# Input projection of a streaming-encoder trunk: token-major columns in three pairs of 512, weights loaded by depth halves

## The chip, the cores and the metric

The kernel runs on one core of a Trainium2 chip. The metric is the device time of one execution in microseconds (us). Before the change three runs took 3122.59, 3122.59 and 3126.39 us.

## The reference

One layer is computed on a sequence of 1024 tokens of width 1024, in float32: a modulated RMS norm, an input projection, three groups of heads (stick-breaking attention, sliding-window attention, gated linear attention), an output projection, and then a retrieval of experts (PEER). The change touches the input projection alone.

```python
h = rms_norm(x, g_norm_mix[l]) * (1.0 + scale1) + shift1
proj = h @ w_in                       # (1024 x 1024) @ (1024 x 2832)
(sb_q, sb_k, sb_v, swa_q, swa_k, swa_v,
 gla_q, gla_k, gla_v, gla_g, gla_lr) = jnp.split(proj, offsets, axis=-1)
```

## The kernel before

The kernel is a sequence of stages, each a block of instructions on the five engines with its own semaphores; a stage starts on every engine when the one before is over on all. `project_in` is the second stage. Its input is the normed `h`, kept transposed in SBUF as a high part `hi` and a low part `lo` (tiles `h_hi`, `h_lo`), each of 8 slices (`KD`) of 128 depth by 1024 tokens. A product of float32 numbers is made of three passes: high by high, low of `h` by high of the weights, high of `h` by low of the weights.

The work is a list, `jobs`, of 16 jobs. Job 0 (`lr`) makes 16 columns, jobs 1 to 8 (`fm`) make 128 columns each with the features on the partitions, and jobs 9 to 15 (`tm`) make 256 columns each (`TMW`) with the tokens on the partitions: for each of 8 tiles of 128 tokens, 24 matmuls of 256 columns over the 8 depth slices, 16 that need the high part of the weights (`w_in_hi`) and then 8 that need the low part (`w_in_lo`). The `tm` jobs are what changes.

Each engine walks the same list in its own order:

- SyncE loads the weights of job n into `raw[n % 2]` (tile `w_in_raw`) when the low part of job n - 2 is made.
- ScalarE makes the high part in `whi[n % 2]`, when job n - 2 is done, and copies the results of the `lr` and `fm` jobs out of PSUM.
- VectorE makes the low part in `wlo`, of which there is one buffer, by a subtraction at L509. It waits for `done`, which TensorE raises at the last matmul of each job, since `wlo` is free only then. Behind it in the program stands the copy of job n - 1 out of PSUM into `tm` (L379), and, in the early jobs, other work of the gates.
- TensorE waits for the high part, for the half of PSUM that it needs (`evacuated`), and at the first tile for the low part (`lo_ready`).

PSUM is one tile `out` (in the trace `w_in_out`) of two halves of four banks. A `tm` job fills one half, two tiles of tokens to a bank, and the next job fills the other one while the first is copied. The order on each engine is written out by hand, in these loops.

Of the kernel before, what the change touches and what calls it, by code (L numbers as in the profile page):

```python
# [21 lines left out]
P = 128  # L22
T = 1024
NT = T // P
D = 1024
KD = D // P
HALF = 512
# [6 lines left out]
RANK = 16  # L34
# [6 lines left out]
NFM = 8  # L41
TMW = 256
NTM = 7
# [276 lines left out]
def project_in(nc, k, d, hi, lo, fm, tm, wide_row):  # L320

    with ExitStack() as ctx:
        sb, ps, sem = allocators(nc, ctx)
        raw = sb("w_in_raw", [P, 2, KD * TMW])
        whi = sb("w_in_hi", [P, 2, KD * TMW], F32R)
        wlo = sb("w_in_lo", [P, KD * TMW], F32R)
        out = ps("w_in_out", [P, 2, 2048])
# [17 lines left out]
        def tiles(a):  # L345
            return a.rearrange("p (t c) -> p t c", c=P)
# [3 lines left out]
        ada_used, row_ready, row_taken, vec, act_vec = map(sem, (  # L350
            "late_w_used", "late_row_ready", "late_row_taken", "late_vec", "gl_act_vec"))
        w_arrived = [sem("w_in_arrived0"), sem("w_in_arrived1")]
        hi_ready, lo_ready, done, evacuated, gate_in, pre_ready, pre_taken, capped, soft_ready, cum_ready, e_ready, \
            q_scaled, k_scaled = map(
                sem, ("w_in_hi_ready", "w_in_lo_ready", "w_in_done", "w_in_evacuated", "gl_gate_in", "gl_pre_ready",
                      "gl_pre_taken", "gl_capped", "gl_soft_ready", "gl_cum_ready", "gl_e_ready", "gl_q_scaled",
                      "gl_k_scaled"))

        jobs = [("lr", 0, RANK)] + [("fm", j, P) for j in range(NFM)] + [("tm", j, TMW) for j in range(NTM)]

        def source(kind, j):
            if kind == "lr":
                return d["w_in_lr"]
            return d["w_in_fm" if kind == "fm" else "w_in_tm"][j]

        def evacuate(eng, n, who):

            kind, j, wide = jobs[n]
            if (kind == "tm") != bool(who):
                return  # L370
            eng.wait_ge(done, n + 1)
            if kind == "fm":
                nc.scalar.activation(fm[:, j], out[:, n % 2, 0:T], ACT.Copy).then_inc(evacuated, 1)
            elif kind == "lr":
                nc.scalar.activation(lr, tiles(out[0:RANK, n % 2, 0:T]), ACT.Copy).then_inc(evacuated, 1)
            else:
                if j == 0:
                    eng.wait_ge(evacuated, n)
                nc.vector.tensor_copy(tm[:, :, j * TMW:(j + 1) * TMW],  # L379
                                      out[:, n % 2].rearrange("p (t c) -> p t c", t=NT)).then_inc(evacuated, 1)  # L380

        with nc.Block(no_gpsimd_drain=True) as block:
            @block.sync
            def _(sp):
                def load_late(i):
                    m, h = late[i]
                    for kk in range(KD):
                        n = KD * i + kk
                        if n >= BUFS:
                            sp.wait_ge(ada_used, n - BUFS + 1)  # L390
                        src = d["w_ada"][kk * P:(kk + 1) * P, m * D + h * HALF:m * D + (h + 1) * HALF]
                        sp.dma_start(ada[n % BUFS], src).then_inc(ada_in[n % BUFS], 16)

                for n, (kind, j, wide) in enumerate(jobs):
                    if n >= 2:
                        sp.wait_ge(lo_ready, n - 1)
                    if kind == "tm":
                        sp.wait_ge(ada_used, LAST)
                    sp.dma_start(raw[:, n % 2, 0:KD * wide], source(kind, j)).then_inc(w_arrived[n % 2], 16)
                    if n == 1:  # L400
                        for dst, name in ((wa, "w_gla_a"), (ba, "b_gla_col"), (fresh, "chunk_fresh")):
                            src = d[name][:, 0:P] if dst is fresh else d[name]
                            sp.dma_start(dst, src).then_inc(gate_in, 16)
                    if 1 <= n <= len(late):
                        load_late(n - 1)

            @block.scalar
            def _(act):
                def logs(g):

                    act.wait_ge(capped, g + 1)
                    s.link(nc.scalar.activation(soft[g], soft[g], ACT.Exp))
                    nc.scalar.activation(soft[g], soft[g], ACT.Ln, bias=1.0).then_inc(soft_ready, 1)

                def exponentials(g):
                    act.wait_ge(cum_ready, g + 1)
                    nc.scalar.activation(soft[g], cum[g], ACT.Exp, scale=1.0 / TAU).then_inc(e_ready, 1)
                    nc.scalar.activation(pre[g], cum[g], ACT.Exp, scale=-1.0 / TAU).then_inc(e_ready, 1)
                    ends = cum[g].rearrange("p t (n c) -> p t n c", c=CHUNK)[:, :, :, CHUNK - 1]
                    nc.scalar.activation(decay[:, g].rearrange("p (t n) -> p t n", t=NT), ends, ACT.Exp,  # L420
                                         scale=1.0 / TAU).then_inc(e_ready, 1)

                s = Steps(act, act_vec)
                load_exp_and_ln(nc)
                for n, (kind, j, wide) in enumerate(jobs):
                    act.wait_ge(w_arrived[n % 2], 16 * (n // 2 + 1))
                    if n >= 2:
                        act.wait_ge(done, n - 1)
                    nc.scalar.activation(whi[:, n % 2, 0:KD * wide], raw[:, n % 2, 0:KD * wide],
                                         ACT.Copy).then_inc(hi_ready, 1)  # L430
                    if n >= 1:
                        evacuate(act, n - 1, 0)
                    for g in range(2):
                        if n == LOG_AT:
                            logs(g)
                        if n == EXP_AT:
                            if g == 0:
                                act.wait_ge(row_ready, len(late))
                            exponentials(g)
                evacuate(act, len(jobs) - 1, 0)  # L440

            @block.vector
            def _(dve):
# [61 lines left out]
                for n, (kind, j, wide) in enumerate(jobs):  # L505
                    dve.wait_ge(hi_ready, n + 1)
                    if n >= 1:
                        dve.wait_ge(done, n)
                    nc.vector.tensor_tensor(wlo[:, 0:KD * wide], raw[:, n % 2, 0:KD * wide],  # L509
                                            whi[:, n % 2, 0:KD * wide].bitcast(F32), ALU.subtract).then_inc(lo_ready, 1)  # L510
                    if n >= 1:
                        evacuate(dve, n - 1, 1)
                    if 2 <= n < len(late) + 2:
                        take(n - 2)
                    if n < len(late):
                        accumulate(n)
                    if n in (ADD_AT, ADD_AT + 1):
                        add_bias(n - ADD_AT)
                    for g in range(2):
                        if n == SCAN_AT:  # L520
                            accumulate_logs(g)
                        if n == SCALE_AT:
                            scale_q_and_k(g)
                    if n == SCALE_AT:
                        dve.wait_ge(q_scaled, 2)
                        dve.wait_ge(k_scaled, 2)
                evacuate(dve, len(jobs) - 1, 1)

            @block.tensor
            def _(pe):  # L530
# [26 lines left out]
                for n, (kind, j, wide) in enumerate(jobs):  # L557
                    if n in (ADD_AT, ADD_AT + 1):
                        gate_rows(n - ADD_AT)
                    pe.wait_ge(hi_ready, n + 1)  # L560
                    if kind == "tm":
                        pe.wait_ge(row_taken, min(n - 2, len(late)))
                        pe.wait_ge(pre_taken, 4)
                    if n >= 2:
                        pe.wait_ge(evacuated, n - 1)
                    wh = whi[:, n % 2, 0:KD * wide].rearrange("p (k c) -> p k c", k=KD)
                    wl = wlo[:, 0:KD * wide].rearrange("p (k c) -> p k c", k=KD)
                    if kind == "tm":
                        for t in range(NT):
                            at = slice(t * P, (t + 1) * P)  # L570
                            low_weights_last = [(hi, wh), (lo, wh)] * KD + [(hi, wl)] * KD
                            for i, (a, b) in enumerate(low_weights_last):
                                if t == 0 and i == 2 * KD:
                                    pe.wait_ge(lo_ready, n + 1)
                                kk = i // 2 if i < 2 * KD else i - 2 * KD
                                mm = nc.tensor.matmul(out[:, n % 2, t * TMW:(t + 1) * TMW], a[:, kk, at], b[:, kk],
                                                      start=i == 0, stop=i == 3 * KD - 1)
                    else:
                        for s in range(2):
# [1825 lines left out]
```

## Time and profile before

| | before |
|---|---|
| runs | 3122.59, 3122.59, 3126.39 us; median 3122.59 |
| profiled execution: its time, its span | 3123.38 us, 3121.6 us |
| TensorE busy | 2973.5 us (95%), 13920 matmuls |
| VectorE, ScalarE, GpSimd busy | 76%, 49%, 58% |
| mean granted TensorE clock | 0.97 |
| token-major jobs of `project_in` | 185.7 to 353.1 us of the span |

The granted clock is the share of full speed that TensorE was given; 1.00 is 2.4 GHz and 0.50 is 1.2 GHz. A matmul row of the trace lasts longer than the step to the next one, since matmuls are pipelined and their ends are modelled: pace is read from starts.

### The profile page before, as it was taken

The page shows a single profiled execution, that of the slowest core. Times are in us where ns is not written, and L with a number is a line of the kernel's source. Part 1 is how long each engine was busy: PE and PEld are TensorE (multiplying, and loading weights), DVE is VectorE, ACT ScalarE, POOL GpSimd, SP SyncE. Part 2 cuts the span into 40 slices and gives each one's busy share as a digit, 9 for nine tenths or more (in the row PEclk, how much of TensorE's full clock was granted, in tenths as well). Part 3 has the DMA queues.
Part 4 walks back from the last instruction along what each step waited for, and adds up shares of the span by engine and source line. Part 5 has one row for each costly group of instructions (what it writes and reads, how often), then busy time and mean ns, then how long its engine had stood idle before and what let it go on. Part 6 is the DMA issues. An engine that isn't in the chain of part 4 may idle for free. (4 is left out here: it accounts for less than half of the span.)

```text
span 3121.6 us, 46621 instructions
## 1 busy us (share of the span) xinstructions
PE 2973.5 (95%) x13920; PEld 2428.8 (78%) x13920; DVE 2371.6 (76%) x4992; ACT 1531.9 (49%) x2186; POOL 1814.5 (58%) x1714
## 2 busy tenths in 40 slices
PE   6999879997999999999989999999999999999996
PEld 3799755676888888777777888888888888888885
DVE  4632355463567878888743999999999999999999
ACT  3210054422233322222223777777777777777775
POOL 2000224513056778777764777777777777777773
PEclk7999888998999999999999999999999999999998
DMA  5621426022433333432435988899988888888897
GB/s 200 209 96 41 170 75 231 1 95 90 135 112 109 110 115 115 128 98 84 139 122 180 325 312 312 317 320 324 318 312 313 315 316 315 311 309 313 316 314 252
DMA packets 242837, 645.57 MB, mean 207 GB/s; under 512 B 54688, under 2 KB 55984, under 8 KB 240816
## 3 DMA queue, kind: packets, MB, share of 16 engines
q1 hardware_dynamic: 135088, 371.12, 33.5%
q0 software_dynamic: 107648, 273.25, 26.2%
q8 instruction: 46, 0.75, 0.1%
q14 instruction: 55, 0.45, 0.0%
HBM read 568.46 MB, written 75.76 MB: 206 GB/s over the span
## 5 line engine op out<-in xcount | busy, mean ns | idle before, releaser
L2109 ACT ACTIVATE ex_prod<-ex_ring,ex_present 128x512 f32<-128x512 f32 x1024 | 694.1, 687 | 287.7 <-DVE total L2192 282.7
L2192 DVE TENSOR_TENSOR total<-total,ex_prod 128x512 f32<-128x512 f32 x1016 | 670.4, 681 | 22.1 <-ACT ex_prod L2109 22.0
L1665 POOL DMA_INDIRECT gate_scratch<-ro_dense_gate,ro_dense_place x512 | 578.5, 1130 | 181.1 <-issue 154.9
L2028 POOL DMA_INDIRECT ex_ring<-peer_v_dram,sp_row x512 | 544.0, 1063 | 195.6 <-issue 127.8
L2023 POOL DMA_INDIRECT ex_pick<-act_scratch,sp_place x512 | 492.3, 962 | 185.7 <-issue 155.9
L2058 PE MATMUL ex_dots<-h_hi_b,px_uhi 128*128 128x512 f32 x1024 | 399.4, 390 | 3.4 <-PEq L1621 3.4
L1495 PE MATMUL ra_dots<-h_hi_a,px_uhi 128*128 128x512 f32 x1024 | 400.9, 392 | 0.0
L2058 PE MATMUL ex_dots<-h_lo_b,px_uhi 128*128 128x512 f32 x1024 | 399.3, 390 | 0.0
L1495 PE MATMUL ra_dots<-h_lo_a,px_uhi 128*128 128x512 f32 x1024 | 399.3, 390 | 0.0
L1484 DVE SCALAR_TENSOR_TENSOR px_ulo<-px_uhi,px_u 128x512 fp32r<-128x512 f32 x256 | 174.5, 724 | 233.5 <-ACT px_uhi L1477 230.2
L1507 ACT ACTIVATE ra_act<-ra_dots 128x512 f32<-128x512 f32 x128 | 76.8, 600 | 511.9 <-PE ra_dots L1499 511.9
L2068 PE MATMUL ex_y<-ex_vhi,ex_whi 128*128 128x512 f32 x768 | 299.5, 390 | 2.7 <-DVE total L2161 2.5
L2068 PE MATMUL ex_y<-ex_vhi,ex_wlo 128*128 128x512 f32 x768 | 298.8, 389 | 0.0
L2068 PE MATMUL ex_y<-ex_vlo,ex_whi 128*128 128x512 f32 x768 | 298.8, 389 | 0.0
L1499 PE MATMUL ra_dots<-h_hi_a,px_ulo 128*128 128x512 f32 x1024 | 260.5, 397 | 27.3 <-DVE px_ulo L1484 27.3
L2161 DVE TENSOR_TENSOR total<-total,ex_y 128x512 f32<-128x512 f32 x378 | 257.8, 682 | 0.0
L2061 PE MATMUL ex_dots<-h_hi_b,px_ulo 128*128 128x512 f32 x1024 | 252.9, 389 | 0.0
L1499 PEld LDWEIGHTS ra_dots<-h_hi_a,px_ulo 128*128 128x128 f32 x1024 | 195.5, 192 | 71.9 <-DVE px_ulo L1484 31.1
L2058 PEld LDWEIGHTS ex_dots<-h_hi_b,px_uhi 128*128 128x128 f32 x1024 | 192.8, 188 | 43.9 <-issue 3.8
L1495 PEld LDWEIGHTS ra_dots<-h_hi_a,px_uhi 128*128 128x128 f32 x1024 | 193.3, 189 | 40.0
L1495 PEld LDWEIGHTS ra_dots<-h_lo_a,px_uhi 128*128 128x128 f32 x1024 | 193.0, 189 | 39.8
L2058 PEld LDWEIGHTS ex_dots<-h_lo_b,px_uhi 128*128 128x128 f32 x1024 | 192.7, 188 | 40.1
(286 smaller groups left out, 5602.6 us busy)
## 6 DMA issues: line engine op xcount, KB each, us to landing
px_u<-peer_u_dram SPq DMA_DIRECT2D x256, 512.0 KB, 5.5
px_v<-peer_v_dram SPq DMA_DIRECT2D x128, 512.0 KB, 7.2
gate_scratch<-clear_zeros SPq DMA_DIRECT2D x16, 2048.0 KB, 18.8
act_scratch<-ra_act SPq DMA_DIRECT2D x128, 256.0 KB, 2.1
ex_g<-gate_scratch SPq DMA_DIRECT2D x128, 256.0 KB
w_in_raw<-w_ada_dram SPq DMA_DIRECT2D x64, 256.0 KB, 4.0
w_ada_half<-w_ada_dram SPq DMA_DIRECT2D x4, 2048.0 KB, 13.9
ro_raw<-w_peer_q_dram SPq DMA_DIRECT2D x8, 1024.0 KB, 5.4
```

The costliest lines, as they stand in the source:

```text
L1484: last = self.nc.vector.scalar_tensor_tensor(self.ulo[:, c, kk], self.uhi[:, c, kk].bitcast(F32), -1.0, self.u[:, c, kk], ALU.mult, ALU.add)
L1495: self.nc.tensor.matmul(self.ps[:, c], self.uhi[:, c, kk], b[:, kk], start=kk == 0 and b is self.hi, stop=False)
L1499: mm = self.nc.tensor.matmul(self.ps[:, c], self.ulo[:, c, kk], self.hi[:, kk], start=False, stop=kk == KD - 1)
L1665: nc.gpsimd.indirect_dma_start(elements, bass.IndirectOffsetOnAxis(ap=places[:, i:i + 1], axis=0), dense_gate[:, t, q:q + 1], None).then_i ...
L2023: nc.gpsimd.indirect_dma_start(weights[:, i:i + 1], None, places, bass.IndirectOffsetOnAxis(ap=picks[:, i:i + 1], axis=0)).then_inc(pick_i ...
L2028: nc.gpsimd.indirect_dma_start(ring[:, i], None, rows, bass.IndirectOffsetOnAxis(ap=which[:, RING * s + i:RING * s + i + 1], axis=0)).then ...
L2058: nc.tensor.matmul(dots[:, c], uhi[:, c, kk], b[:, kk], start=kk == 0 and b is hi, stop=False)
L2061: mm = nc.tensor.matmul(dots[:, c], ulo[:, c, kk], hi[:, kk], start=False, stop=kk == KD - 1)
L2068: mm = nc.tensor.matmul(dst, w[:, b, c, t * P:(t + 1) * P], x[:, b, c, half * HALF:(half + 1) * HALF], start=opens and c == 0 and w is whi ...
L2109: nc.scalar.activation(prod[:, h], ring[:, i, h * HALF:(h + 1) * HALF], ACT.Copy, scale=present[:, b, i:i + 1]).then_inc(prod_ready, 1)
L2161: nc.vector.tensor_tensor(dst, dst, y[:, n % 2], ALU.add).then_inc(y_added, 1)
L2192: nc.vector.tensor_tensor(total[:, t, at], total[:, t, at], prod[:, h], ALU.add).then_inc(row_added, 1)
```

## The change

The first six `tm` blocks of columns become three pairs, so that a matmul makes 512 columns in place of 256. A pair is two jobs of kind `pair`: the first holds both blocks' weights of the lower four depth slices, the second those of the upper four. A pair uses all eight banks of PSUM, one for each tile of 128 tokens, which stay open over both jobs. In each job TensorE goes over all eight tiles with the high part of the weights (64 matmuls) and then over all eight with the low part (32 matmuls); `turns` has tiles 4 to 7 ahead of 0 to 3. Each tile of the second job raises `tile_done` when it is closed, the last one `done`. VectorE copies each bank by itself (512 columns), eight copies a pair, and the next pair's first matmul to a bank waits for its copy. The seventh block stays a job of kind `tm` and uses the half of PSUM with tiles 4 to 7.

```diff
--- before.py
+++ after.py
...
+        tile_done = sem("w_in_tile_done")
...
-        jobs = [("lr", 0, RANK)] + [("fm", j, P) for j in range(NFM)] + [("tm", j, TMW) for j in range(NTM)]
+        PAIRS = NTM // 2
+        jobs = [("lr", 0, RANK)] + [("fm", j, P) for j in range(NFM)] \
+            + [("pair", j, TMW) for j in range(2 * PAIRS)] + [("tm", NTM - 1, TMW)]
+        ACT_JOBS = NFM + 1
+        assert NTM == 2 * PAIRS + 1 and jobs[ACT_JOBS][0] == "pair"
+        turns = list(range(NT // 2, NT)) + list(range(NT // 2))
+
+        def bank(t):
+            return out[:, t // 4, t % 4 * HALF:(t % 4 + 1) * HALF]
...
+            if kind == "pair":
+                return d["w_in_tm"][j // 2 * 2:j // 2 * 2 + 2][:, :, j % 2 * KD // 2 * TMW:(j % 2 + 1) * KD // 2 * TMW] \
+                    .rearrange("j p c -> p j c")
...
+        def evacuate_dve(n):
+
+            kind, j, wide = jobs[n]
+            if kind == "pair" and j % 2:
+                if j == 1:
+                    nc.vector.wait_ge(evacuated, ACT_JOBS)
+                for i, t in enumerate(turns):
+                    if i < NT - 1:
+                        nc.vector.wait_ge(tile_done, (NT - 1) * (j // 2) + i + 1)
+                    else:
+                        nc.vector.wait_ge(done, n + 1)
+                    nc.vector.tensor_copy(tm[:, t, j // 2 * HALF:(j // 2 + 1) * HALF], bank(t)).then_inc(evacuated, 1)
+            elif kind == "tm":
+                nc.vector.wait_ge(done, n + 1)
                 nc.vector.tensor_copy(tm[:, :, j * TMW:(j + 1) * TMW],
-                                      out[:, n % 2].rearrange("p (t c) -> p t c", t=NT)).then_inc(evacuated, 1)
+                                      out[:, 1].rearrange("p (t c) -> p t c", t=NT)).then_inc(evacuated, 1)
...
-                    if kind == "tm":
+                    if n >= ACT_JOBS:
                         sp.wait_ge(ada_used, LAST)
-                    sp.dma_start(raw[:, n % 2, 0:KD * wide], source(kind, j)).then_inc(w_arrived[n % 2], 16)
+                    dst = raw[:, n % 2, 0:KD * wide]
+                    if kind == "pair":
+                        dst = dst.rearrange("p (j c) -> p j c", j=2)
+                    sp.dma_start(dst, source(kind, j)).then_inc(w_arrived[n % 2], 16)
...
                     nc.vector.tensor_tensor(wlo[:, 0:KD * wide], raw[:, n % 2, 0:KD * wide],
                                             whi[:, n % 2, 0:KD * wide].bitcast(F32), ALU.subtract).then_inc(lo_ready, 1)
                     if n >= 1:
-                        evacuate(dve, n - 1, 1)
+                        evacuate_dve(n - 1)
...
-                    if kind == "tm":
-                        pe.wait_ge(row_taken, min(n - 2, len(late)))
+                    if n == ACT_JOBS:
                         pe.wait_ge(pre_taken, 4)
-                    if n >= 2:
+                    if 2 <= n <= ACT_JOBS:
                         pe.wait_ge(evacuated, n - 1)
+                    if kind == "pair":
+                        wh = whi[:, n % 2].rearrange("p (j k c) -> p k j c", j=2, c=TMW)
+                        wl = wlo[:].rearrange("p (j k c) -> p k j c", j=2, c=TMW)
+                        low_half, last_half = KD // 2 * (j % 2), j % 2 == 1
+                        for i, t in enumerate(turns):
+                            at = slice(t * P, (t + 1) * P)
+                            if n == ACT_JOBS and t == NT - 1:
+                                pe.wait_ge(row_taken, len(late) - 1)
+                            if n == ACT_JOBS and t == 0:
+                                pe.wait_ge(evacuated, ACT_JOBS)
+                                pe.wait_ge(row_taken, len(late))
+                            if j and not last_half:
+                                pe.wait_ge(evacuated, ACT_JOBS + NT * (j // 2 - 1) + i + 1)
+                            for kk in range(KD // 2):
+                                for a in (hi, lo):
+                                    nc.tensor.matmul(bank(t), a[:, low_half + kk, at], wh[:, kk],
+                                                     start=not last_half and kk == 0 and a is hi, stop=False)
+                        pe.wait_ge(lo_ready, n + 1)
+                        for i, t in enumerate(turns):
+                            at = slice(t * P, (t + 1) * P)
+                            for kk in range(KD // 2):
+                                mm = nc.tensor.matmul(bank(t), hi[:, low_half + kk, at], wl[:, kk], start=False,
+                                                      stop=last_half and kk == KD // 2 - 1)
+                            if i == NT - 1:
+                                mm.then_inc(done, 1)
+                            elif last_half:
+                                mm.then_inc(tile_done, 1)
+                        continue
                     wh = whi[:, n % 2, 0:KD * wide].rearrange("p (k c) -> p k c", k=KD)
                     wl = wlo[:, 0:KD * wide].rearrange("p (k c) -> p k c", k=KD)
                     if kind == "tm":
+                        pe.wait_ge(evacuated, ACT_JOBS + NT * PAIRS - NT // 2)
                         for t in range(NT):
                             at = slice(t * P, (t + 1) * P)
                             low_weights_last = [(hi, wh), (lo, wh)] * KD + [(hi, wl)] * KD
@@ -573,7 +626,7 @@
                                 if t == 0 and i == 2 * KD:
                                     pe.wait_ge(lo_ready, n + 1)
                                 kk = i // 2 if i < 2 * KD else i - 2 * KD
-                                mm = nc.tensor.matmul(out[:, n % 2, t * TMW:(t + 1) * TMW], a[:, kk, at], b[:, kk],
+                                mm = nc.tensor.matmul(out[:, 1, t * TMW:(t + 1) * TMW], a[:, kk, at], b[:, kk],
                                                       start=i == 0, stop=i == 3 * KD - 1)```

What this does to the order of VectorE stands in two pieces of its program, with what each row waits for. The line of the subtraction (`w_in_lo`) is L509 before and L534 after. Before, from the second of the `tm` jobs:

```order
147 L509 TENSOR_TENSOR w_in_lo<-w_in_raw,w_in_hi 128x2048 [waits w_in_done,w_in_hi_ready]
148 L379 COPY tm<-w_in_out 128x8x256 [waits w_in_evacuated,w_in_done]
149 L509 TENSOR_TENSOR w_in_lo<-w_in_raw,w_in_hi 128x2048 [waits w_in_done,w_in_hi_ready]
150 L379 COPY tm<-w_in_out 128x8x256 [waits w_in_done]
151 L502 SCALAR_TENSOR_TENSOR fm<-fm,tm 128x1024 [waits gl_e_ready]
```

After, from the same place to the second pair's copies:

```order
147 L534 TENSOR_TENSOR w_in_lo<-w_in_raw,w_in_hi 128x2048 [waits w_in_done,w_in_hi_ready] x2
148 L399 COPY tm<-w_in_out 128x512 [waits w_in_tile_done,w_in_evacuated]
149 L399 COPY tm<-w_in_out 128x512 [waits w_in_tile_done] x6
150 L399 COPY tm<-w_in_out 128x512 [waits w_in_done]
151 L527 SCALAR_TENSOR_TENSOR fm<-fm,tm 128x1024 [waits gl_e_ready]
152 L528 TENSOR_TENSOR fm<-fm,tm 128x1024
153 L527 SCALAR_TENSOR_TENSOR fm<-fm,tm 128x1024 [waits gl_e_ready]
154 L528 TENSOR_TENSOR fm<-fm,tm 128x1024
155 L534 TENSOR_TENSOR w_in_lo<-w_in_raw,w_in_hi 128x2048 [waits w_in_hi_ready,w_in_done,gl_k_scaled,gl_q_scaled]
156 L534 TENSOR_TENSOR w_in_lo<-w_in_raw,w_in_hi 128x2048 [waits w_in_done,w_in_hi_ready]
157 L399 COPY tm<-w_in_out 128x512 [waits w_in_tile_done] x7
158 L399 COPY tm<-w_in_out 128x512 [waits w_in_done]
```

Where each subtraction had one copy behind it, two subtractions now stand together and then eight copies; the second of the two subtractions is that of the next pair's first job, and it stands ahead of the copies of the pair before.

On TensorE the piece is the start of a job. Before, the last matmuls of one `tm` job and the first of the next, which goes to the other half of PSUM:

```order
492 L576 MATMUL w_in_out<-w_in_hi,h_lo 128x256
493 L576 MATMUL w_in_out<-w_in_lo,h_hi 128x256 x8
494 L576 MATMUL w_in_out<-w_in_hi,h_hi 128x256 [waits gl_pre_taken,w_in_evacuated,late_row_taken,w_in_hi_ready]
495 L576 MATMUL w_in_out<-w_in_hi,h_lo 128x256
496 L576 MATMUL w_in_out<-w_in_hi,h_hi 128x256
```

After, the end of the first pair and the start of the second, each of whose tiles goes to a bank that the first pair used:

```order
487 L611 MATMUL w_in_out<-w_in_lo,h_hi 128x512 [waits w_in_lo_ready]
488 L611 MATMUL w_in_out<-w_in_lo,h_hi 128x512 x31
489 L605 MATMUL w_in_out<-w_in_hi,h_hi 128x512 [waits w_in_evacuated,w_in_hi_ready]
490 L605 MATMUL w_in_out<-w_in_hi,h_lo 128x512
491 L605 MATMUL w_in_out<-w_in_hi,h_hi 128x512
492 L605 MATMUL w_in_out<-w_in_hi,h_lo 128x512
493 L605 MATMUL w_in_out<-w_in_hi,h_hi 128x512
494 L605 MATMUL w_in_out<-w_in_hi,h_lo 128x512
495 L605 MATMUL w_in_out<-w_in_hi,h_hi 128x512
496 L605 MATMUL w_in_out<-w_in_hi,h_lo 128x512
497 L605 MATMUL w_in_out<-w_in_hi,h_hi 128x512 [waits w_in_evacuated]
```

The wait for the low part has moved behind 64 matmuls, and the wait for `evacuated` stands at each tile of a pair's first job.

## Rows read from the trace of the kernel before

**Rows 1.** The page: busy time of the engines, and the chain that ended last, by engine.

```profile
PE 2973.5 (95%) x13920; PEld 2428.8 (78%) x13920; DVE 2371.6 (76%) x4992; ACT 1531.9 (49%) x2186; POOL 1814.5 (58%) x1714
...
PE 44%; DVE 1%; issue 1%; ACT 0%; ACTq 0%; DVEq 0%
```

**Rows 2.** Windows, token-major jobs: length, busy PE, PEld, DVE, ACT, POOL, clock, DMA.

```profile
185.70:353.10 167.40, 163.22 (x1345) 161.58 (x1343) 41.38 (x36) 16.67 (x13) 0.00 (x0) 1.00 0.09 32
```

**Rows 3.** Timeline, the stage's end: start, length, engine, line, operation.

```profile
353.12 2.29 DVE L379 COPY tm<-w_in_out 128x2048 f32<-128x2048 f32 x1 [19.27 <-PE w_in_out L576]
...
355.81 2.99 DVE L1138 TENSOR_TENSOR gl_kdecayed<-fm,wide_row 128x1024 f32<-128x1024 f32 x2 [0.39 <-PEq L382]
```

**Rows 4.** Timeline, TensorE, the first `tm` job's first and sixteenth matmul.

```profile
185.71 0.28 PE L576 MATMUL w_in_out<-w_in_hi,h_hi 128*128 128x256 f32 x1
...
187.51 0.28 PE L576 MATMUL w_in_out<-w_in_hi,h_lo 128*128 128x256 f32 x1
```

**Rows 5.** Timeline, the start of the second `tm` job, TensorE and VectorE.

```profile
208.59 1.12 PE L576 MATMUL w_in_out<-w_in_lo,h_hi 128*128 128x256 f32 x8
...
209.82 2.29 DVE L509 TENSOR_TENSOR w_in_lo<-w_in_raw,w_in_hi 128x2048 fp32r<-128x2048 f32 x1 [13.89 <-PE w_in_out L576]
212.03 2.28 DVE L379 COPY tm<-w_in_out 128x2048 f32<-128x2048 f32 x1
...
212.16 0.51 PE L576 MATMUL w_in_out<-w_in_lo,h_hi 128*128 128x256 f32 x2 [0.54 <-DVE w_in_lo L509]
```

**Rows 6.** Timeline, matmuls of 512 columns, a `fm` job and a later stage.

```profile
180.69 0.40 PE L585 MATMUL w_in_out<-h_hi,w_in_hi 128*128 128x512 f32 x1
...
183.90 0.39 PE L585 MATMUL w_in_out<-h_hi,w_in_lo 128*128 128x512 f32 x1
...
1369.09 0.39 PE L1495 MATMUL ra_dots<-h_hi_a,px_uhi 128*128 128x512 f32 x1
...
1372.48 0.39 PE L1495 MATMUL ra_dots<-h_lo_a,px_uhi 128*128 128x512 f32 x1
```

**Rows 7.** Instructions of `w_in_out`: moving operand in one run, in four.

```profile
L539 PE MATMUL w_in_out<-wide_row,neg_ones x8: 590/590/591, 92.4 to 132.5; 128*128 128x512 f32 x8
...
L554 PE MATMUL w_in_out<-tm x8: 587/587/692, 110.6 to 125.9; 16*128 16x512 f32 x8
```

**Rows 8.** Copies of 512 columns from PSUM by shape; VectorE rows back to back.

```profile
L714 DVE COPY mix_out<-sb_out 128x512 f32<-128x512 f32 x4 | 2.7, 684 | 7.3 <-PE sb_out L670 7.3
...
3086.75 0.68 DVE L2161 TENSOR_TENSOR total<-total,ex_y 128x512 f32<-128x512 f32 x1
3087.35 1.28 DVE L2192 TENSOR_TENSOR total<-total,ex_prod 128x512 f32<-128x512 f32 x2
```

**Rows 9.** Timeline, TensorE, first matmuls after a stall; idle time in brackets.

```profile
1367.14 2.11 PE L1499 MATMUL ra_dots<-h_hi_a,px_ulo 128*128 128x512 f32 x8 [2.92 <-DVE px_ulo L1484]
...
1377.61 3.78 PE L1499 MATMUL ra_dots<-h_hi_a,px_ulo 128*128 128x512 f32 x8 [4.74 <-DVE px_ulo L1484]
...
1471.42 3.58 PE L1499 MATMUL ra_dots<-h_hi_a,px_ulo 128*128 128x512 f32 x8 [4.59 <-DVE px_ulo L1484]
...
1519.48 3.67 PE L1499 MATMUL ra_dots<-h_hi_a,px_ulo 128*128 128x512 f32 x8 [2.64 <-DVE px_ulo L1484]
...
1696.50 0.47 PE L2058 MATMUL ex_dots<-h_hi_b,px_uhi 128*128 128x512 f32 x1 [3.36 <-PEq L1621]
```

**Rows 10.** Windows of half a microsecond at two of these stalls' ends.

```profile
1471.50:1472.00 0.50, 0.50 (x2) 0.40 (x3) 0.50 (x5) 0.00 (x0) 0.50 (x1) 0.68 0.00 0
...
1519.50:1520.00 0.50, 0.50 (x1) 0.48 (x2) 0.50 (x2) 0.00 (x0) 0.50 (x1) 0.50 0.01 0
```

**Rows 11.** Timeline, TensorE, matmuls behind the stall before L2058.

```profile
1697.52 0.63 PE L2058 MATMUL ex_dots<-h_lo_b,px_uhi 128*128 128x512 f32 x1
...
1699.65 0.63 PE L2058 MATMUL ex_dots<-h_hi_b,px_uhi 128*128 128x512 f32 x1
```

**Rows 12.** Instructions of `w_in_raw` from 170 to 300 us: its loads.

```profile
DMA to landing us min/median/max: 4.7/4.8/4.9
```

More of the change, by code:

```diff
@@ L363, in source, with evacuate_act @@
                 return d["w_in_lr"]
+            if kind == "pair":
+                return d["w_in_tm"][j // 2 * 2:j // 2 * 2 + 2][:, :, j % 2 * KD // 2 * TMW:(j % 2 + 1) * KD // 2 * TMW] \
+                    .rearrange("j p c -> p j c")
             return d["w_in_fm" if kind == "fm" else "w_in_tm"][j]
-        def evacuate(eng, n, who):
+        def evacuate_act(n):
             kind, j, wide = jobs[n]
-            if (kind == "tm") != bool(who):
-                return
-            eng.wait_ge(done, n + 1)
             if kind == "fm":
+                nc.scalar.wait_ge(done, n + 1)
                 nc.scalar.activation(fm[:, j], out[:, n % 2, 0:T], ACT.Copy).then_inc(evacuated, 1)
             elif kind == "lr":
+                nc.scalar.wait_ge(done, n + 1)
                 nc.scalar.activation(lr, tiles(out[0:RANK, n % 2, 0:T]), ACT.Copy).then_inc(evacuated, 1)
-            else:
-                if j == 0:
-                    eng.wait_ge(evacuated, n)
+        def evacuate_dve(n):
[11 more added lines that the diff above has]
+                nc.vector.wait_ge(done, n + 1)
                 nc.vector.tensor_copy(tm[:, :, j * TMW:(j + 1) * TMW],
-                                      out[:, n % 2].rearrange("p (t c) -> p t c", t=NT)).then_inc(evacuated, 1)
+                                      out[:, 1].rearrange("p (t c) -> p t c", t=NT)).then_inc(evacuated, 1)
         with nc.Block(no_gpsimd_drain=True) as block:
@@ L431, in _ @@
                     if n >= 1:
-                        evacuate(act, n - 1, 0)
+                        evacuate_act(n - 1)
                     for g in range(2):
@@ L439, in _ @@
                             exponentials(g)
-                evacuate(act, len(jobs) - 1, 0)
             @block.vector
@@ L526, in _ @@
                         dve.wait_ge(k_scaled, 2)
-                evacuate(dve, len(jobs) - 1, 1)
+                evacuate_dve(len(jobs) - 1)
             @block.tensor
```

## The prediction

> **What bounds the kernel now.** I read the page first: TensorE is busy 95% of the span, and of what the chain that ended last covers (the last stage) TensorE's work is 44% of the span and nothing else over 1% [rows 1]. So the end is set by the stages one after another, and a change in an early stage moves it by what that stage gains or loses. Then I cut the trace by windows. The token-major jobs of `project_in` fill the stretch from 185.70 to 353.10; VectorE is busy for 41 us of those 167, ScalarE for 17, and the granted clock is full (1.00, which is 2.4 GHz) [rows 2]. After them, the timeline shows that nothing of the next stage begins before the last copy out of PSUM is through: the copy runs from 353.12 for 2.29, VectorE's first work for the next stage starts at 355.81 [rows 3]. What this stretch takes is therefore passed on whole.
>
> Inside it, the timeline of TensorE shows what sets the pace. The first and the sixteenth matmul of 256 columns start at 185.71 and 187.51: 15 steps of 0.120 us [rows 4]. 7 jobs of 192 are 1344 matmuls, 1344 x 0.120 = 161.3 us. The stretch from the first matmul (185.71) to the end of the last one's step is 167.2 us (VectorE's last copy starts at 353.12, 0.39 after the last matmul's start as at 209.43 and 209.82, so its step ends near 352.9) [rows 3, 5]. The other 5.9 us are the seven job starts. At one of them the weights' low part is started at 209.82, the copy follows at 212.03, and TensorE, which had only 16 matmuls that don't need the low part, goes on at 212.16 after 0.54 us of idleness, with a first step that is 0.1 longer [rows 5]. That is some 0.8 us at each of seven.
>
> **The change part by part.**
>
> *Wider matmuls.* 1152 matmuls of 256 columns become 576 of 512; 192 of 256 stay in the last job. No 512-column form with these operands exists before, but others with the same kinds do: 15 steps from 1369.09 to 1372.48 are 0.226 us each, and 14 steps of `project_in`'s own feature-major jobs, from 180.69 to 183.90, are 0.229 [rows 6]. I take the first, with one more digit 0.2267, since the longer run of rows behind it is steady. Two narrow steps are 0.240, so 0.0133 is saved per wide matmul: 576 x 0.0133 = **-7.7 us**. By 0.229 it would be -6.3. The moving operand now comes in two runs of 256, 4 KB apart. Whether that costs anything is bounded from the other side by 0.240 (all of the saving gone) and by this pair: a matmul of 512 columns whose moving operand is in four separate runs took 587 ns, one from a single run 590 [rows 7]. The second is nearest, so I take nothing for it.
> The Trainium skill, "TensorE: Matmul & The Clock Gate", section "Back-to-back issue gap", gives a stream of matmuls a fixed cost of about 2.5 ns each beyond its columns. By that the wide form would save only 576 x 2.5 ns = 1.4 us, an estimate from that page, and the sum below would come out 6.3 us higher. The trace disagrees: 2 x 0.120 - 0.227 is 13 ns.
>
> *The low part of the weights.* In a pair job TensorE has 64 high-part matmuls (14.5 us) ahead of the first that needs the low part, which is ready some 2.7 us after the job's start (209.82 + 2.29 against 209.43), so the 0.8 us is gone at six jobs. At the last job TensorE starts later than the low part is ready (below), so it is gone there too: **-5.9 us**.
>
> *The copies.* This is the part that costs. All eight PSUM banks belong to one pair, so the next pair can't begin a bank until its copy is done. The diff gives each tile a semaphore of its own, but VectorE's order says when the copies run: the low part of the next job stands ahead of the eight copies, and it waits for `done`, the end of the whole job before. When the copies begin, every tile has long been closed; `tile_done` makes nothing earlier. Queued behind this subtraction are the eight copies, and TensorE waits for the first of them. From the start X of the pair's last matmul: it ends at X + 0.39 [rows 6], VectorE starts 0.11 later (matmuls end at 209.71, subtraction 209.82) [rows 5], hands over to the copy after 2.21 (209.82 to 212.03) [rows 5], a copy of 512 columns takes 0.68 [rows 8], and TensorE goes on 0.06 later. That is X + 3.45, where the next matmul would have started at X + 0.23; with 0.1 for the longer first step, **3.3 us**, of which the trace will show about 3.05 as idle. It happens after pair 0 and after pair 1: 2 x 3.3 = 6.6. Later banks don't wait: copies follow each other each 0.60 us (3086.75 to 3087.35) [rows 8], a bank's eight matmuls take 1.8. The last job needs the four banks of one half, so three copies more: 3.3 + 3 x 0.60 = 5.1, idle about 4.85. Together **+11.8 us**.
>
> *The clock.* A stall of this length can cost more than itself. In the stage at L1499 the same loop stalls at full clock: after 2.92 us of idleness its eight matmuls take 2.11; after 4.74, 4.59 and 2.64 us they take 3.78, 3.58 and 3.67 [rows 9]. The windows show the granted clock on its way to 0.50 (1.2 GHz) in the half microsecond from 1471.5 and at 0.50 from 1519.5, just as work resumed [rows 10]. At the low level steps are 0.426 us (1697.52 to 1699.65, five) [rows 11]; a fall costs 3.67 - 2.11 = 1.6 us when it lasts for eight matmuls, and 12 x 0.2 = 2.4 us if for twelve. Of the stalls between 2.6 and 3.4 us here, two were followed by a fall (2.64, and the 3.36 before L2058, whose matmuls soon stand 0.43 apart) and one was not (2.92); both above 4.5 were [rows 9, 11]. I charge the pair boundaries 2/3 x 1.6 each and the last one 1.9 (3.4 us of 256-column work at half speed): 2.1 + 1.9 = **+4.0 us**, bounds 0 and 7.
> The Trainium skill, same page, section "Part 1: The HAM clock gate", calls the clock's bookkeeping free-running: it does not start with the program. The stalls of 2.64 and 2.92 us with opposite outcomes agree.
>
> *What is hidden.* Each weight load now has two runs of 4 KB per partition. It is issued a job ahead and this stretch's loads land at most 4.9 us after their issue, against jobs of 22 [rows 12]. The first pair waits for the last late row and for ScalarE's last copy only at its fifth bank, 32 matmuls or 7.3 us in; that copy is one instruction of an idle ScalarE, so nothing. VectorE's extra work (24 copies of 0.60 = 14.4 us in place of six of 2.2 = 13.2) lies beside TensorE except where counted. ScalarE's part doesn't change.
>
> **Sum.** -7.7 - 5.9 + 11.8 + 4.0 = +2.2 us. The profiled execution took 3123.38 (span 3121.6 and 1.8 around it), which is 0.8 above the runs' median of 3122.59 and inside their spread. Against its own time the sum is 3125.6, against the median 3124.8; I forecast **3125**. A measurement of this kernel can tell about 0.2%, 6.2 us, from no change, so this is no change.
>
> **The rivals.**
> 1. *The clock stays up* at all or nearly all three stalls: 3125.6 - 4.0, about 3121.6. For it: the stall of 2.92. Against: the four others in the same rows. The verdict would be the same. Chance 0.14.
> 2. *The copies are hidden* as tiles close, so that TensorE never waits: -7.7 - 5.9 = -13.6, 3109.8, faster by 0.4%. For it: a semaphore per tile. Against: VectorE's order, in which the subtraction that waits for the whole job stands first. It would decide if that subtraction did not wait, and I see nothing that lifts the wait. Chance 0.03.
> 3. *The moving operand in two runs is slower*, or the wide form gives nothing: at 0.240 a step the saving of 7.7 is gone, +9.9, about 3133, slower by 0.3%. It decides from 0.234 a step on (+2.2 + 576 x 0.007 = +6.2). For it: no row has just this operand. Against: the pair 587 and 590. Chance 0.07.
> 4. *Everything at its dear end*: the clock falls at all three stalls and stays down for twelve matmuls each time (+7 in place of +4), and the wide steps are the 0.229 of [rows 6] (+1.3): 3129.9, and slower by 0.2% with any half microsecond on top. For it: one mechanism, the clock, holds most of it, and it has done so once above. Against: it must do so three times. Chance 0.06.
> The forecast itself (3121 to 3129) has 0.70.
>
> **Numbers.** Faster holds rival 2 and the far end of rival 1: 0.06. Slower holds rival 3, most of rival 4: 0.12. The rest, 0.82, is within 0.2%. The range reaches from rival 1 to rival 4, with a little on either side because the three runs of before alone spread over 3.8 us: 3119 to 3131.
>
> **What would show it.** In the profile after: 512-column steps of 0.227 within a pair; a chain of waits in which TensorE waits for VectorE's first copy twice with 3.0 to 3.1 us and once, before the last job, with about 4.9; no wait for the low part; the granted clock at 0.50 for 3 to 5 us behind most of these; the stretch 1 to 4 us longer than 167. Wrong would be: idle times under 1 us at the pair boundaries (the copies hidden), steps of 0.24, or a new wait on a load.

## The result, and the profile after

The changed kernel takes 3128.26 us (median of 22 runs, 3121.95 to 3132.15) against 3122.19 before (22 runs, 3117.04 to 3126.39). The ratio is 1.002 with a 95% interval of 1.0014 to 1.0026: slower by 6.1 us, 4.4 to 8.1. The forecast was 3125, and no change that can be told from none as the likeliest verdict; the time lies inside the range of 3119 to 3131, on its dear side. The prediction took 6.2 us as the least that can be told; with 22 runs of each kernel the 6.1 us are clear of none.

The windows over the token-major stretch (length, busy PE, PEld, DVE, ACT and POOL, granted clock, DMA) answer to [rows 2]. First the profiled execution of the changed kernel:

```profile
186.20:356.60 170.40, 159.17 (x769) 134.83 (x767) 42.53 (x54) 16.68 (x13) 0.00 (x0) 0.96 0.09 31
```

The same in two further profiles of it:

```profile
185.10:357.40 172.30, 161.03 (x769) 136.27 (x767) 42.53 (x54) 16.67 (x13) 0.00 (x0) 0.95 0.10 31
```

```profile
185.00:357.30 172.30, 161.05 (x769) 136.21 (x767) 42.52 (x54) 16.67 (x13) 0.00 (x0) 0.95 0.10 31
```

TensorE's work has shrunk (163.2 us busy in [rows 2], 159 to 161 now, part of it at half clock), and yet the stretch is 3.0, 4.9 and 4.9 us longer than 167.4: the clock is no longer full and TensorE is idle for 11.2 us of the stretch (3.15, 3.15 and 4.94). The timeline of the first boundary between pairs, which answers to [rows 5], shows where:

```profile
226.80 3.11 PE L611 MATMUL w_in_out<-w_in_lo,h_hi 128*128 128x512 f32 x13
...
230.01 2.29 DVE L534 TENSOR_TENSOR w_in_lo<-w_in_raw,w_in_hi 128x2048 fp32r<-128x2048 f32 x1 [19.47 <-PE w_in_out L611]
232.22 4.27 DVE L399 COPY tm<-w_in_out 128x512 f32<-128x512 f32 x7
233.05 0.65 PE L605 MATMUL w_in_out<-w_in_hi,h_hi 128*128 128x512 f32 x1 [3.15 <-DVE tm L399]
233.50 0.63 PE L605 MATMUL w_in_out<-w_in_hi,h_lo 128*128 128x512 f32 x1
233.93 0.63 PE L605 MATMUL w_in_out<-w_in_hi,h_hi 128*128 128x512 f32 x1
```

The pair's last matmul ends at 229.91. VectorE is free all that time (19.47 us of idleness), begins the subtraction at 230.01 and only then the copies; TensorE starts 3.15 us after it stopped, and its steps are 0.43, not 0.227. Ahead of the last job it is the same with three more copies:

```profile
326.78 2.29 DVE L534 TENSOR_TENSOR w_in_lo<-w_in_raw,w_in_hi 128x2048 fp32r<-128x2048 f32 x1 [19.47 <-PE w_in_out L611]
328.99 4.87 DVE L399 COPY tm<-w_in_out 128x512 f32<-128x512 f32 x8
331.61 0.55 PE L629 MATMUL w_in_out<-w_in_hi,h_hi 128*128 128x256 f32 x1 [4.94 <-DVE tm L399]
```

Windows of 1 us behind the three stalls show the granted clock (the third figure from the end) at the low level or on its way to it; 0.50 is 1.2 GHz:

```profile
233.00:234.00 1.00, 0.95 (x3) 0.79 (x4) 1.00 (x2) 0.00 (x0) 0.00 (x0) 0.59 0.57 115
281.00:282.00 1.00, 0.43 (x1) 0.46 (x2) 1.00 (x3) 0.00 (x0) 0.00 (x0) 0.50 0.47 74
331.00:332.00 1.00, 0.39 (x2) 0.42 (x3) 1.00 (x3) 0.00 (x0) 0.00 (x0) 0.50 0.00 0
```

The page of the changed kernel has TensorE busy for as long as before, with 576 matmuls less:

```profile
PE 2972.5 (95%) x13344; PEld 2405.7 (77%) x13344; DVE 2374.6 (76%) x5010; ACT 1531.4 (49%) x2186; POOL 1801.2 (58%) x1714
```

### The profile page after: what moved, and what is told of

It reads as the page before. It is cut to its first block and busy times, and to the rows that moved or that the text cites. A ratio compares the mean times of both kernels' runs of the same rounds, so it can differ in the third digit from the quotient of the medians.

```text
span 3128.9 us, 45478 instructions
## 1 busy us (share of the span) xinstructions
PE 2972.5 (95%) x13344; PEld 2405.7 (77%) x13344; DVE 2374.6 (76%) x5010; ACT 1531.4 (49%) x2186; POOL 1801.2 (58%) x1714
## 5 line engine op out<-in xcount | busy, mean ns | idle before, releaser
L1718 POOL DMA_INDIRECT gate_scratch<-ro_dense_gate,ro_dense_place x512 | 568.1, 1109 | 195.2 <-issue 154.6
```

What stands on the lines that cost most here:

```text
L1718: nc.gpsimd.indirect_dma_start(elements, bass.IndirectOffsetOnAxis(ap=places[:, i:i + 1], axis=0), dense_gate[:, t, q:q + 1], None).then_i ...
```

## The experiments

My theory: wide matmuls and the late wait for the low part gain 13.6 us, and three stalls behind VectorE's subtraction, with the clock that they cost, take 16 and more back. Its rival after the result: part of the 6.1 us lies outside the projection. Times are medians; "stretch" is from the first token-major matmul to the last copy's start, 167.4 before, and "routing" the time from the first matmul of L1694 to the first of L2058 (lines of before), 945.9 in the profile before.

**Copies first.** On VectorE the pair's copies move ahead of the next job's subtraction.

```diff
                     if n >= 1:
+                        evacuate_dve(n - 1)
                         dve.wait_ge(done, n)
                     nc.vector.tensor_tensor(wlo[...], raw[...], whi[...], ALU.subtract).then_inc(lo_ready, 1)
-                    if n >= 1:
-                        evacuate_dve(n - 1)
```

> The changed kernel with one move: on VectorE the eight copies of a pair stand ahead of the subtraction that makes the next job's low part. My theory (the price of the change is the three stalls behind that subtraction and the clock that they cost, 11.8 + 4.5 us; what is gained, 13.6 us, is real): no stall of TensorE at a pair's start, clock 1.00 through the stretch, stretch 167.4 - 13.6 = 153.8 us, 3122.2 - 13.6 = about 3108.6 us, ratio 0.9956. Rival (some 3 us of the loss sit outside the projection and come with the new program whatever the stalls do): stretch 153.8 us as well, but 3111.6 us, ratio 0.9966.

Measured: 3111.08 us, ratio 0.9962 (0.9948 to 0.9976). The windows over its stretch, and its timeline at the first boundary:

```profile
184.70:339.80 155.10, 153.97 (x769) 131.14 (x767) 44.51 (x55) 16.69 (x13) 0.00 (x0) 1.00 0.11 34
```

```profile
227.48 0.69 DVE L399 COPY tm<-w_in_out 128x512 f32<-128x512 f32 x1 [0.22 <-PE w_in_out L610]
228.38 0.69 DVE L399 COPY tm<-w_in_out 128x512 f32<-128x512 f32 x1 [0.21 <-PE w_in_out L610]
...
228.99 2.28 DVE L535 TENSOR_TENSOR w_in_lo<-w_in_raw,w_in_hi 128x2048 fp32r<-128x2048 f32 x1
```

```profile
228.19 0.39 PE L604 MATMUL w_in_out<-w_in_hi,h_hi 128*128 128x512 f32 x1
...
230.91 0.39 PE L604 MATMUL w_in_out<-w_in_hi,h_hi 128*128 128x512 f32 x1
```

The last two rows are the next pair's first matmul and its thirteenth: twelve steps of 0.227 us, as the prediction has them. Now each copy does follow its tile's close. The stretch is 155.1 and the clock full; the 1.3 us above 153.8 are one wait that I had overlooked, for the low part at the last job (1.07 us idle), which without the long stall is no longer covered. So the stalls and their clock are what turned the change's gain into a loss. The total, 10.5 us under before by the medians of this comparison (the ratio gives 11.9), doesn't tell the two theories apart: 0.9956 and 0.9966 both lie in the interval.

**Narrow matmuls.** Each 512-column matmul of the pair jobs becomes two of 256, on `wh[:, kk, half]`.

```diff
                                 for a in (hi, lo):
-                                    nc.tensor.matmul(bank(t), a[:, low_half + kk, at], wh[:, kk], ...)
+                                    for half in range(2):
+                                        nc.tensor.matmul(bank(t)[:, half * TMW:(half + 1) * TMW],
+                                                         a[:, low_half + kk, at], wh[:, kk, half], ...)
                         ...                               # the low part's loop likewise
```

> The changed kernel with each matmul of 512 columns issued as two of 256, all else alike. My theory: steps of 0.120 us, so 576 x 0.0133 = 7.7 us more than the changed kernel, 3128.3 + 7.7 = 3136 us, ratio to before 1.0044; the stalls of 3.15, 3.15 and 4.94 us stay. Rival (the wide form in two runs gives nothing): the same time as the changed kernel, 1.002.

Measured: 3134.64 us, ratio 1.0038 (1.0024 to 1.0052), 6.4 us over the changed kernel's median. Its stretch:

```profile
186.30:364.00 177.70, 166.41 (x1345) 165.68 (x1343) 42.55 (x55) 16.66 (x13) 0.00 (x0) 0.97 0.09 30
```

177.7 is 7.3 us over the first profile of the changed kernel, against 7.7 worked out, but only 5.4 over the two others: which figure comes out depends on how long the clock stayed down. The rival's 1.002 lies outside the interval. The wide form's gain is real, and its moving operand in two runs costs nothing that shows. Two versions below, neither of which stalls, measure the gain without the clock.

**One bank first.** Only the first bank's copy stands ahead of the subtraction (`AHEAD = 1`), seven behind it.

```diff
+                        evacuate_dve(n - 1, 0)            # the banks i < AHEAD
                         dve.wait_ge(done, n)
                     ...                                   # the subtraction
                         evacuate_dve(n - 1)               # the other banks
```

> The changed kernel with the first bank's copy alone ahead of the subtraction, the other seven behind it. My theory of the clock (only long stalls let it fall): TensorE does the first bank's eight matmuls (1.8 us) and then waits for the second bank about 3.3 - 1.8 = 1.5 us, idle 1.3, with the clock up; before the last job it still waits about 4.4 us idle and the clock falls. Against the changed kernel: 2 x (1.8 + 1.6) + 0.6 = 7.4 us less, 3120.9 us, ratio 0.9996. Rival (the clock falls at any stall): 3.2 us more, 3124.1, ratio 1.0006.

Measured: 3120.09 us, ratio 0.9991 (0.9982 to 1.0), stretch 164.0. Timeline of its three waits, then windows behind the second and the third:

```profile
231.15 0.50 PE L612 MATMUL w_in_out<-w_in_hi,h_hi 128*128 128x512 f32 x1 [1.17 <-DVE tm L405]
...
276.14 0.50 PE L612 MATMUL w_in_out<-w_in_hi,h_hi 128*128 128x512 f32 x1 [1.17 <-DVE tm L405]
...
322.42 0.55 PE L636 MATMUL w_in_out<-w_in_hi,h_hi 128*128 128x256 f32 x1 [4.27 <-DVE tm L405]
```

```profile
276.00:277.00 1.00, 0.86 (x4) 0.73 (x5) 1.00 (x3) 0.00 (x0) 0.00 (x0) 1.00 0.71 98
322.00:323.00 1.00, 0.58 (x3) 0.61 (x4) 1.00 (x3) 0.00 (x0) 0.00 (x0) 0.50 0.00 0
```

The two waits of 1.17 us leave the clock at 1.00, the one of 4.27 doesn't. Both sizes are near what my theory had (1.3 and 4.4), and so is the time (3120.9 expected); the rival's ratio of 1.0006 lies outside the interval.

**A later start.** The kernel before with its last copy of this stage made twice.

```diff
                 evacuate(dve, len(jobs) - 1, 1)
+                dve.wait_ge(evacuated, len(jobs))
+                nc.vector.tensor_copy(tm[:, :, (NTM - 1) * TMW:NTM * TMW], out[:, (len(jobs) - 1) % 2]...)
```

> The kernel before with the last copy out of PSUM in this stage made twice, so that every later stage starts 2.2 us later and nothing else changes. Theory A (a later start is passed on one to one): 3122.2 + 2.2 = 3124.4, ratio 1.0007. Theory B (the later stages answer to a later start with more, as the changed kernel's 3.0 us in the stretch and 6.1 in all would have it): about 3126.6, ratio 1.0014.

Measured: 3123.78 us against 3121.60 for before in this comparison, 2.2 us more; the ratio of 1.0005 (0.9996 to 1.0014) makes it 1.6. Theory B's 1.0014 is the interval's very edge. So a later start is passed on one to one as far as this can tell, which was seen for 2.3 us and not for the 3 to 5 of the change.

**Low part last, in the kernel before.** In each token-major job all matmuls with the high part of the weights go ahead of those with the low part.

```diff
-                        for t in range(NT):               # 16 high, then 8 low, tile by tile
+                        for low in range(2):              # 128 high over all tiles, then 64 low
+                            if low:
+                                pe.wait_ge(lo_ready, n + 1)
+                            for t in range(NT):
                             ...
```

> The kernel before with one move: in each token-major job all eight tiles' matmuls with the high part of the weights come ahead of those with the low part (two open tiles in a bank). My theory (the wait for the low part is 0.8 us at each of seven job starts): no such wait, the stretch 167.4 - 5.7 = 161.7 us, ratio 0.9982. Rival (that wait is made up for elsewhere, so the change's gain lay in the width alone): stretch 167 us, ratio 1.0.

Measured: 3112.71 us, ratio 0.9973 (0.9962 to 0.9984). Its stretch has TensorE busy from end to end:

```profile
187.40:348.90 161.50, 161.44 (x1345) 161.22 (x1343) 41.40 (x37) 16.68 (x13) 0.00 (x0) 1.00 0.10 34
```

161.5 is 5.9 us less, the term to the tenth. The median fell by more, 9.5 us (8.4 by the ratio); the interval, 5.0 to 11.9 us, holds 5.9, and what the rest is stays open.

**Both.** The version with the copies first, and the same reordering in the last job.

> The changed kernel with the copies ahead of the subtraction, and with the last job's low-part matmuls behind all its high-part ones. My theory: the one wait left in the version with the copies first (1.07 us for the low part at the last job, 1.2 with its longer first step) goes, stretch 155.1 - 1.2 = 153.9 us, ratio 0.9958. Rival: the last job then waits for something else and the stretch stays at 155.

Measured: 3111.7 us, ratio 0.9968 (0.9956 to 0.9979). The stretch is the 153.8 that the prediction's terms give without stalls:

```profile
185.60:339.40 153.80, 153.77 (x769) 131.09 (x767) 44.50 (x54) 16.68 (x13) 0.00 (x0) 1.00 0.11 35
```

Both this version and the one before it keep the clock at 1.00 and have no wait of TensorE in the stretch, and in TensorE's work they differ by the wide form alone (576 matmuls of 512 columns in place of 1152 of 256): 161.5 - 153.8 = 7.7 us, which is the prediction's term.

The total is no shorter than with the copies first alone: its routing took 949.0 us, 3.1 more than in the first profile of that version. That made the routing the question.

**Repeats, and one more semaphore.** The two kernels unchanged, twice each more; the kernel before with one unused semaphore (`tile_done = sem("w_in_tile_done")`) at the place of the change's; the version with the copies first once more.

> The changed kernel once more, unchanged, for its stages. Theory A (the projection alone is longer; the rest of the 6.1 us is the spread of the expert routing, which took 944.9 to 949.1 us in six profiles whatever the projection did): stretch 170 to 171, routing anywhere in 944 to 950. Theory B (the routing is longer with this program): routing at 949 again.

> The kernel before once more, unchanged. Theory A: stretch 167.4, routing anywhere in 944 to 950. Theory B: routing at 945 or 946 again.

> The kernel before with the changed kernel's additional semaphore taken at the same place and used by nothing, so that every later stage's semaphores have the numbers that they have after the change. The routing stage took 945.9 and 941.6 us in two profiles of the kernel before and 949.1 and 948.6 in two of the changed one. Theory A (spread alone, or a cause that is not this): ratio 1.000, routing 941 to 947. Theory B (the numbering moves the routing by some 3 us): ratio 1.001, routing 948 to 949.

> The changed kernel a third time, for its stages. If the routing stage is really longer with this program: 947 or more again. If it was spread: anywhere in 941 to 950.

> The kernel before a third time, for its stages. If the routing stage is really longer with the changed program: here under 947 again. If it was spread: anywhere in 941 to 950. Stretch 167.4 in either case.

> The version with the copies first once more. In its first profile the routing stage took 945.9 us with no stall of TensorE 430 us into it, while the changed kernel shows that stall and 948.5 to 949.1 us in three of three. If which of the two a run falls into belongs to the program: 944 to 946 without the stall again, and about 3110.5 us. If it is a draw in each run: either, and times spread over 3 to 4 us. Stretch 155.1 us.

Measured, in the order of the texts:

- changed, second profile: 3128.86 us (one run). The stretch of 172.3 missed the 170 to 171 of theory A; the routing of 948.6 is what theory B had.
- before, second profile: 3117.7 us (one run). The routing of 941.6 lies below what either theory had.
- before with one more semaphore: 3121.79 us, ratio 1.0002 (0.9993 to 1.0011), routing 941.6: theory A.
- changed, third profile: 3128.47 us (one run), routing 948.5, over 947 again.
- before, third profile: 3122.46 us (one run), routing 944.9, under 947 again.
- copies first, again: 3112.71 us, ratio 0.9968 (0.9956 to 0.998), routing 949.1 with the stall, where the first profile had neither: the course is not the program's alone.

The stages of all profiles, by the starts of their first instructions:

| kernel | stretch, us | routing, us | stall at about 430 us of the routing |
|---|---|---|---|
| before, three profiles | 167.4, 167.4, 167.4 | 945.9, 941.6, 944.9 | none |
| before with one more semaphore | 167.4 | 941.6 | none |
| before, later start | 169.7 | 944.9 | none |
| before, low part last | 161.5 | 944.2 | none |
| changed, three profiles | 170.4, 172.3, 172.3 | 949.1, 948.6, 948.5 | 1.51, 1.54, 1.50 us |
| changed, one bank first | 164.0 | 948.1 | 1.20 |
| changed, narrow | 177.7 | 945.0 | none |
| changed, copies first, two profiles | 155.1, 155.1 | 945.9, 949.1 | none, 1.20 |
| changed, both | 153.8 | 949.0 | 1.20 |

So the routing has two courses, 941.6 to 945.9 and 948.1 to 949.1, and the same program can take either. The semaphore's number is not what chooses, as far as one profile shows. That profile was longer elsewhere: 401.1 us between the stretch and the routing, where the three of before have 396.9 to 397.9; why is open. What marks the courses stands in the timeline. Before, the short course (GpSimd's subtraction `ro_wlo` and VectorE's `px_ulo`):

```profile
1175.84 1.27 DVE L1484 SCALAR_TENSOR_TENSOR px_ulo<-px_uhi,px_u 128x512 fp32r<-128x512 f32 x2
1176.57 5.16 POOL L1654 TENSOR_TENSOR ro_wlo<-ro_raw,ro_whi 128x1024 fp32r<-128x1024 f32 x2
```

And in the changed kernel, the long one, with the instructions of that line (shortest, median and longest, ns) last:

```profile
1179.75 4.74 POOL L1707 TENSOR_TENSOR ro_wlo<-ro_raw,ro_whi 128x1024 fp32r<-128x1024 f32 x2
1180.29 5.36 DVE L1537 SCALAR_TENSOR_TENSOR px_ulo<-px_uhi,px_u 128x512 fp32r<-128x512 f32 x2
1185.70 2.12 PE L1552 MATMUL ra_dots<-h_hi_a,px_ulo 128*128 128x512 f32 x8 [1.51 <-DVE px_ulo L1537]
...
L1537 DVE SCALAR_TENSOR_TENSOR px_ulo<-px_uhi,px_u x3: 680/684/4757, 1180.3 to 1189.7; 128x512 fp32r<-128x512 f32 x3
```

Where VectorE is first by 0.7 us, its two instructions take 1.27 us; where GpSimd is first by 0.5, one of them takes 4.76 in place of 0.68, and TensorE, which needs it, stalls. All eight profiles without that stall have the first order and all six with it the second. The later stalls then stand elsewhere too. That this order makes the longer course is argued, not shown: no run changed it alone, and the stall itself is 1.2 to 1.5 us. Nor is it all: within the short course another subtraction of the same line, some 621 us into the routing, took 3.3, 4.6 or 5.8 us, and in seven of the eight such profiles the routing took 941.6, 944.2 to 944.9 and 945.9 us in that order (the narrow version, 3.3 and 945.0, does not fit).

## Why the prediction was right, and where its sum fell short

- **Place and mechanism of the stalls: right.** Idle times of 3.15, 3.15 and 4.94 us against 3.05 and 4.85; `tile_done` makes nothing earlier; shown by both the trace and the copies-first version, which takes 15.3 us out of the stretch of 170.4 by VectorE's order alone.
- **Wider matmuls: right.** 7.7 us between the two stretches without a stall (161.5 and 153.8), 7.7 worked out; 7.3 and 5.4 where the clock is in it. The fixed 2.5 ns, which would make it 1.4 us, do not describe these matmuls. The prediction puts them down to a stream of matmuls; the section of the Trainium skill that it names, "TensorE: Matmul & The Clock Gate", "Back-to-back issue gap", calls N/2.4 + 2.5 ns the gap of an isolated matmul; for back-to-back ones the same page has it in the section "Wait — 56ns, not 53.3ns?". Here 0.120 and 0.227 us a step leave 13 ns beyond the columns, at either width.
- **Low part of the weights: right.** 5.9 us by its own experiment. That the last job is free of the wait holds only behind the long stall; without it 1.3 us come back (155.1 against 153.8).
- **The clock: mis-sized.** I charged two thirds of a fall at each boundary and 1.9 us at the last, 4.0 in all. In three profiles the clock fell after nine of nine stalls. With 153.8 us for the work and 12.0 for the stalls (3.15, 3.15 and 4.94 idle, each 0.26 longer in steps), the three stretches leave 4.6, 6.5 and 6.5 us for the clock. By the starts of the matmuls, a fall at a boundary lasted for six to thirteen steps and cost 1.3 to 2.8 us, where I charged 1.1; the last one cost 1.7 to 2.4, where I charged 1.9. I priced a fall by its first eight matmuls. Twelve stood in the prediction as a dear end that [rows 9] and [rows 11] don't show, but the trace of before has it: behind the stall of 4.74 us twelve steps, from 1377.61, lead to this matmul:

```profile
1382.90 0.41 PE L1495 MATMUL ra_dots<-h_hi_a,px_uhi 128*128 128x512 f32 x1
```

  In the second profile of the changed kernel one lasts for thirteen:

```profile
280.23 0.77 PE L605 MATMUL w_in_out<-w_in_hi,h_hi 128*128 128x512 f32 x1 [3.15 <-DVE tm L399]
280.79 0.63 PE L605 MATMUL w_in_out<-w_in_hi,h_lo 128*128 128x512 f32 x1
...
285.91 0.43 PE L605 MATMUL w_in_out<-w_in_hi,h_lo 128*128 128x512 f32 x1
```

  Hence +4.3 us for the stretch in the mean of the three, where the sum had +2.2.
- **What I didn't foresee: the routing.** Its mean is 948.7 in the three profiles of the changed kernel and 944.1 in those of before, while the stages between `project_in` and it are 0.8 shorter. With the stretch that is 8 us between the profiles' means, more than the 6.1 (4.4 to 8.1) of the timed runs but of their order; a part of the loss, some 2 us and perhaps more, comes from here. The prediction passed the stretch's change on whole and put the later stages at nothing. In truth one of them has two courses, and the changed program falls into the long one more often (three of three, and three of five among its variants, against none of six before and its variants). That the measured time still lies in the range is luck in this part: the range was drawn for the clock, the steps and the spread of the runs, not for this. Why the changed program takes the long course is open. Neither the later start nor the semaphore's number is the reason, by single profiles of each. The number of TensorE's instructions fits better than the kernel's kind: the long course came in six of seven profiles with 13344 matmuls and in none of seven with 13920, the narrow version among these; but that is a count of profiles, and no run changed the length of the program alone.

## What to carry to other kernels

A semaphore per tile gives nothing while the consumer's queue holds, ahead of it, an instruction that waits for the whole job: read the order of the engine that copies before believing in overlap. The one call moved here turns a loss of 0.2% into a gain of 0.3 to 0.4%. When all banks belong to one job, price every stall twice, in idle time and in the steps at half clock behind it; and when two stages' times don't add up to the total's change, take several profiles and compare them stage by stage.

## What the runs showed of the hardware beyond this

TensorE's granted clock stayed at 1.00 over both waits of 1.17 us. It fell to 0.50 after all nine of 3.15 and 4.94 us in the changed kernel, after the three of the narrow version (3.15, 3.15, 4.94) and after the one of 4.27; [rows 9] had one of 2.92 without a fall and one of 2.64 with one. In some of these it fell only when work had resumed: behind the narrow version's first stall seven steps of 0.12 to 0.19 us come before those of 0.21. A subtraction of VectorE with two SBUF inputs stood still while GpSimd subtracted: 4.76 us in place of 0.68, with its end 0.56 us behind that of the second of two GpSimd instructions in a row (1185.05 and 1184.49). The Trainium skill, "SBUF — State Buffer", section "Who interferes with whom", says that the two engines share a port pair, and that the first to come holds it for its whole instruction. The trace agrees, and here the wait went on over two instructions of GpSimd. The short course of the routing takes 941.6 to 945.9 us and the long one 948.1 to 949.1, and the order of these two engines, half a microsecond apart, goes with it in fourteen of fourteen profiles.
